# Full expert blocks of a mixture of experts: which operand of the gate and up products is held in TensorE, and which is streamed

## The diff under test

In full blocks the gate and up products now hold the turned tokens and stream the matrix, 256 columns a pass: 8 matmuls a matrix and not 16. The result has the rows of the block on the partitions. VectorE writes the activated product back into `ex_g`, TensorE turns it by two transposes into the free half of the gate's PSUM bank, VectorE copies it to `ex_hT`, and the down product waits for that copy. In mixed pairs the two transposes stand behind the half block's products; in full pairs those of the first block stand behind the second block's gate product, those of the second block behind the first block's down product.

```diff
                 def up(s, bank, w):
 
+                    for t in range(KT):
+                        last = pe.matmul(ps[:, bank, 0:F], xT[:, s, t, :], w[:, t, :], start=(t == 0), stop=(t == KT - 1))
+                    return last
+
+                def turn_h(s, n):
+
+                    pe.wait_ge(m.hm, n)
                     for f in range(FT):
-                        for t in range(KT):
-                            last = pe.matmul(ps[:, bank, f * P:(f + 1) * P], w[:, t, f * P:(f + 1) * P],
-                                             xT[:, s, t, :], start=(t == 0), stop=(t == KT - 1))
-                    return last
+                        last = pe.transpose(ps[:, 4 * s, F + f * P:F + (f + 1) * P], ex_g[:, s, f * P:(f + 1) * P], ident)
+                    last.then_inc(m.ht, 1)
...
                 def down(s, it):
 
                     w2 = expert(s)[2]
-                    pe.wait_ge(m.hm, it * 2 + (s + 1))
+                    pe.wait_ge(m.hc, it * 2 + (s + 1))
...
                     up(s, 4 * s, w1).then_inc(m.g1, 1)
                     after(pe, m.yc, drained)
+                    if s:
+                        turn_h(0, it * 2 + 1)
                     turn_x(1 - s, turn_n, turn_rows)
...
                     up_half()
+                    turn_h(0, it * 2 + 1)
                     turn_x(0, it * 16 + 32)
...
                     down(0, it)
                     pe.wait_ge(m.xc, it * 2 + 3)
+                    turn_h(1, it * 2 + 2)
                     down(1, it)
...
-                    dve.tensor_tensor(ex_hT[:, s].rearrange("p f n -> p (f n)"), ps[:, 1 + 6 * s, 0:F], ex_g[:, s, :], MUL).then_inc(m.hm, 1)
+                    dve.tensor_tensor(ex_g[:, s, :], ps[:, 1 + 6 * s, 0:F], ex_g[:, s, :], MUL).then_inc(m.hm, 1)
+
+                def copy_hT(s, n):
+
+                    dve.wait_ge(m.ht, n)
+                    dve.tensor_copy(ex_hT[:, s].rearrange("p f n -> p (f n)"), ps[:, 4 * s, F:2 * F]).then_inc(m.hc, 1)
...
                     dve.tensor_tensor(half_h, ps[:, 4, P:2 * P], half_g, MUL).then_inc(m.hm, 1)
+                    copy_hT(0, it * 2 + 1)
                     copy_xT(0, it * 2 + 3)
-                    dve.wait_ge(m.ht, it + 1)
+                    dve.wait_ge(m.ht, it * 2 + 2)
                     dve.tensor_copy(half_hT, ps[:, 4, F:F + P]).then_inc(m.hc, 1)
                 for it in full_pairs(dve, split, pairs):
                     copy_xT(1, it * 2 + 2)
                     gate_up(0, it)
+                    copy_hT(0, it * 2 + 1)
                     copy_xT(0, it * 2 + 3)
                     gate_up(1, it)
+                    copy_hT(1, it * 2 + 2)
```

More of the change, by code:

```diff
@@ L1160, in down_half @@
                     w2 = expert(1)[2]
-                    pe.wait_ge(m.hc, it + 1)
+                    pe.wait_ge(m.hc, it * 2 + 2)
                     pe.wait_ge(m.w2[1], it * 16 + 16)
```

## The computation

```python
def swiglu(t, w1, w3, w2):
    return (jax.nn.silu(t @ w1) * (t @ w3)) @ w2     # w1, w3: 1024 x 256, w2: 256 x 1024

def block(acc, inp):
    toks, ws, e = inp
    y = swiglu(hf[toks], w1[e], w3[e], w2[e])
    return acc.at[toks].add((y * ws[:, None]).astype(acc.dtype)), None
...
out = routed + swiglu(hf, ws1, ws3, ws2)
```

## The kernel as it stood

| what | value |
|---|---|
| time, median of 3 | 2754.29 us (2752.41 to 2756.09) |
| profiled execution: own time | 2751.41 us |
| profiled execution: span, mean granted TensorE clock | 2749.6 us, 0.927 |
| PE busy | 2453.7 us (89%) |
| PEld (weight loads, beside PE) busy | 1524.0 us (55%) |
| DVE, ACT, POOL busy | 705.8, 344.2, 439.4 us |
| HBM read and written | 615.76 and 65.59 MB, 248 GB/s over the span |
| chain that ended last | PE 47%, DMA 37% (the adds to `sum_rows` 29%), DVE 7% |
| gate and up products of full blocks, L1134 | 4800 passes, 623.2 us busy |
| turning of tokens, L1127 | 1088 passes, 165.2 us busy |
| down products of full blocks, L1154 | 600 passes, 268.6 us busy |

### One profiled run, no edit

One profiled execution on the slowest core, in us unless ns is written; L12 is line 12 of the kernel. 1 busy time (PEld: TensorE's weight loads), 2 busy tenths in 40 slices (PEclk: granted clock), 3 DMA queues, 4 the chain that ended last, 5 costly groups with the idle time before them and its releaser, 6 DMA issues.

```text
span 2749.6 us, 32606 instructions
## 1 busy us (share of the span) xinstructions
PE 2453.7 (89%) x12043; PEld 1524.0 (55%) x12043; DVE 705.8 (26%) x1296; ACT 344.2 (13%) x533; POOL 439.4 (16%) x586
## 2 busy tenths in 40 slices
PE   4799999999979999999898958759899999999895
PEld 0344444444445676666666823225566666666684
DVE  1404040402134111111111149954511111111112
ACT  1201011111110111111111120022011111111111
POOL 0000000000010222322232200000022222332222
PEclk7799999999969999999999979779999999999998
DMA  9610101111054999999999643411299999999984
GB/s 346 228 61 31 61 31 61 66 62 59 16 185 192 367 339 337 352 356 341 345 345 328 244 167 107 173 62 77 96 369 343 350 343 350 351 356 351 328 294 164
DMA packets 171421, 621.02 MB, mean 226 GB/s; under 512 B 29866, under 2 KB 38494, under 8 KB 135530
## 3 DMA queue, kind: packets, MB, share of 16 engines
q1 hardware_dynamic: 128946, 544.25, 51.8%
q0 software_dynamic: 42432, 76.19, 11.1%
HBM read 615.76 MB, written 65.59 MB: 248 GB/s over the span
## 4 chain that ended last, share of the span: by engine, by line
PE 47%; DMA 37%; DVE 7%; issue 6%; ACT 1%; POOLq 1%; POOL 0%; DVEq 0%; SPq 0%; ACTq 0%
DMA sum_rows<-arena 29%; PE ps L1134 7%; PE ps L985 6%; DMA arena<-u_rows,arena 4%; PE ps L1022 4%; PE ps L993 4%; DVE arena L1653 4%; PE ps L1154 3%; PE ps L1009 3%; DMA ring<-in_mod_w 2%; PE ps L1249 2%; PE ps L964 2%; PE ps L970 2%; PE ps L1061 2%; PE ps L1127 2%
## 5 line engine op out<-in xcount | busy, mean ns | idle before, releaser
L1134 PEld LDWEIGHTS ps<-arena,ring 128*128 128x128 f32 x4800 | 599.1, 207 | 58.5 <-issue 53.8
L1134 PE MATMUL ps<-arena,ring 128*128 128x128 f32 x4800 | 623.2, 293 | 2.7 <-issue 2.7
L700 POOL DMA_INDIRECT sum_rows<-arena x134 | 214.7, 1602 | 882.6 <-DMA sum_rows<-arena 560.2
L1154 PE MATMUL ps<-ring,arena 128*128 128x512 f32 x600 | 268.6, 592 | 0.0
L1127 PE MATMUL ps<-cst,arena 128*128 128x128 f32 (+1 forms) x1088 | 165.2, 292 | 85.6 <-DMA arena<-u_rows,arena 83.1
L1142 PE MATMUL ps<-ring,arena 128*64 128x256 f32 x1888 | 216.8, 382 | 0.0
L1127 PEld LDWEIGHTS ps<-cst,arena 128*128 128x128 f32 (+1 forms) x1088 | 136.3, 196 | 126.8 <-DMA arena<-u_rows,arena 87.5
L1611 DVE COPY arena<-ps 128x512 f32<-128x512 f32 x59 | 40.8, 692 | 606.4 <-PE ps L1127 606.4
L849 ACT ACTIVATE arena<-ps,arena 128x1024 f32<-128x1024 f32 (+1 forms) x134 | 124.0, 926 | 496.1 <-PE ps L1154 331.6
L1154 PEld LDWEIGHTS ps<-ring,arena 128*128 128x128 f32 x600 | 108.8, 190 | 111.4 <-issue 111.4
L689 POOL DMA_INDIRECT arena<-u_rows,arena x140 | 149.6, 1068 | 128.1 <-POOL arena L682 109.3
(11 more groups left out here) (257 smaller groups left out, 1842.7 us busy)
## 6 DMA issues: line engine op xcount, KB each, us to landing
ring<-in_moe_w SPq DMA_DIRECT2D x402, 1024.0 KB, 12.3
ring<-in_mod_w SPq DMA_DIRECT2D x20, 2048.0 KB, 12.9
ring<-in_ret_w_in SPq DMA_DIRECT2D x8, 2048.0 KB, 9.0
ring<-in_conv_w SPq DMA_DIRECT2D x6, 2048.0 KB, 15.9
ring<-in_ret_w_in SPq DMA_DIRECT2D x8, 1024.0 KB, 7.9
ring<-in_ret_w_out SPq DMA_DIRECT2D x4, 2048.0 KB, 7.4
ring<-in_mod_w POOLq DMA_DIRECT2D x8, 1024.0 KB, 15.5
ring<-in_shared_w SPq DMA_DIRECT2D x6, 1024.0 KB, 7.8
```

What stands on the lines that cost most here:

```text
L700: pool.indirect_dma_start(dst, bass.IndirectOffsetOnAxis(ap=idx_col[:, 2 + s:3 + s], axis=0), yb[:, s, 0:W] if halves else yb[:, s, :], No ...
L1134: last = pe.matmul(ps[:, bank, f * P:(f + 1) * P], w[:, t, f * P:(f + 1) * P], xT[:, s, t, :], start=(t == 0), stop=(t == KT - 1))
L1154: last = pe.matmul(ps[:, (5, 2)[s] + half, :], ex_hT[:, s, f, :], w2[:, f, half * W:(half + 1) * W], start=(f == 0), stop=(f == FT - 1))
```

## A guess before measuring

The prediction took DMA engines and the chain of adds to bound mixed pairs, TensorE the 8 full pairs. It summed 2754 + 5 (new wait) - 3 (earlier buffers) = 2756 us, with a range of 2743 to 2768 us.

## Measured

The edit hardly moved the run time (+0.19%).

Over 20 runs of each, run side by side, the kernel with the change took 2757.65 us and the kernel before 2751.45 us (medians). The ratio is 1.0019 (95% interval 1.001 to 1.0028), that is some 5 us longer (3 to 8 us); the two medians lie 6.2 us apart, inside that. One of the 20 runs of the kernel before took 6265.23 us, which hardly moves a median. The profiled execution has a span of 2757.7 us and a mean granted clock of 0.927, as before.

What follows compares the result with a forecast made beforehand.

Steps and rivals of the forecast that it cites:

- The full pairs, 8 of 67, are limited by TensorE, the mixed pairs are not: Mixture-of-experts loops: TensorE is busy all of 20 us in full pairs; DMA engines limit mixed pairs at share 0.97.
- The chain of adds to the sum rows: Mixed pairs, 1200 to 1300 us: the chain of waits is nothing but these adds, one behind the other.
- Streaming the matrix saves as much as the two transposes cost; the sum is nil: One full block on TensorE: 32 passes of 256 columns save 0.3 us, two transposes cost 0.3 us.
- The down product must wait for VectorE's copy, 0.6 us: Second block of a full pair: copy about 0.4 us plus hand-overs about 0.2 us, ahead of its down product.
- The sum for the full pairs, 5 us: The new wait of 0.6 us in 8 full pairs adds 5 us to the kernel.
- 3 us off for weight buffers that come free earlier in the mixed pairs: Mixed pairs: buffers free 0.1 to 0.2 us earlier, worth at most a few us; 3 us taken off.
- The forecast time: Whole kernel: 2756 us predicted, from 2754 us before; chance 0.45 of landing within 0.2%.
- The new wait could lower the clock of the product behind it, 1.6 us in 8 pairs: Full pairs' down product: the wait lowers its clock, kernel at 2768 us; chance of slower overall 0.35.
- The DMA engines' spare 3% could be filled by the earlier release and make the kernel faster: Mixed pairs: filling a third of 0.6 us spare gives 12 us less over 59, 2747 us; chance of faster overall 0.20.
- The 22.2 us a pair: Mixed pairs: the length of a pair, of which over 3 us a changed TensorE load can only shift.

## Afterwards

### Why the prediction was right, and which terms were off

The main cause: in a full pair, the second block's activated rows are turned directly ahead of the down product that needs them, so that TensorE stands still while VectorE copies them out of PSUM. The exposed turning costs 0.79 us in each of 8 full pairs, 6.3 us; what the streaming saves (0.48 us a pair) and what the transposes take by themselves (0.43 us) nearly cancel. With the two transposes moved into the middle of the first block's down product, and nothing else changed, a full pair fell from 23.69 to 22.90 us (22.95 us before the change), and the kernel's ratio to the kernel before fell from 1.0019 (1.001 to 1.0028) to 0.9996 (0.9981 to 1.0011). It is the pairs in the trace that decide it; the intervals of the whole runs just touch.

- *The full pairs, 8 of 67, are limited by TensorE, the mixed pairs are not.* Right. With the change in the mixed pairs alone the ratio was 1.0001 (0.9989 to 1.0013). With it in the full pairs alone a full pair took the whole 23.69 us; the ratio, 1.0011 (0.9997 to 1.0025), doesn't tell it from nil. The chain of adds to the sum rows, which the prediction named for the mixed pairs, is not in the windows that it pointed to, but the chain that ended last bears it out: 99.0% of it from 1200 to 1300 us are these adds.
- *Streaming the matrix saves as much as the two transposes cost; the sum is nil.* Right to 0.05 us a pair, with both terms too large. With the streaming alone, and the turning of the activated rows left out, a full pair fell from 22.95 to 22.47 us, by 0.48 us; with the four transposes put in and their copies hidden, it took 22.90 us, 0.43 us more. The prediction had 0.6 us for each of the two. It read lengths with modelled ends (7.31 us where the start times give 7.14 us), and for the transposes a row behind a wait (eight in 1.29 us, where eight with no wait take 0.89 us from start to start). That the two errors cancel is luck.
- *The down product must wait for VectorE's copy, 0.6 us.* The right mechanism, sized a quarter too small: between the transposes directly ahead of the product and the same ones half a product earlier lie 23.69 - 22.90 = 0.79 us. Of this, 0.68 us is the stretch from the transposes' start to the down product's start, 0.90 us, less the 0.22 us that two transposes take anyway: 0.42 us until the copy starts, 0.42 us of copy, 0.06 us until TensorE goes on. The other 0.11 us is the down product itself, 3.54 us from start to start where the one with no wait takes 3.43 us; why is open. The prediction had the 0.4 us of copy and 0.2 us for the hand-overs (measured 0.26 us), and nothing for the longer product.
- *The sum for the full pairs, 5 us.* It is -0.48 + 0.43 + 0.79 = 0.74 us, in 8 pairs 5.9 us. The measured ratio of 1.0019 is 5 us, with 3 to 8 us in its interval.
- *3 us off for weight buffers that come free earlier in the mixed pairs.* This step is not borne out. In layer 0 the mixed pairs took 21.28 us before and 21.29 us with the change. In layer 1 they took 21.25 and 21.14 us, but 21.16 us also where they were left as before and only the full pairs were changed, so this difference is not the change's. With the streaming alone, where TensorE had least to do, layer 0 took 21.30 us, and TensorE's wait for gathered tokens grew by 15 us (83.1 to 98.0 us), as much as its work shrank. The whole runs don't shut out 3 us: with the change in the mixed pairs alone the interval reaches down to 0.9989, 3 us less. Without this term the sum would have been 5 us slower, the measured size, and the prediction of 2 us slower would have leaned more plainly to slower.
- *The forecast time.* It lies within 2 us of the measured 2757.65 us, and in part by luck: it starts from 2754.29 us for the kernel before, which took 2751.45 us over 20 runs, and it adds 2 us where the change costs some 5 us.
- *The new wait could lower the clock of the product behind it, 1.6 us in 8 pairs.* It did not happen. The granted clock of the windows with full pairs is 1.00 with the waits of 0.52 us in them, and the product behind takes 0.11 us more, not 1.6 us.
- *The DMA engines' spare 3% could be filled by the earlier release and make the kernel faster.* It was not: the share of a stretch of mixed pairs (1200 to 1300 us) is 0.97 before and after, and the mean length of the mixed pairs did not fall by more than its spread. The 22.2 us a pair that the prediction reckoned with is one of the longer pairs; the mean before was 21.3 us.

### What to carry to other kernels

When a result has to be turned before its next use, the transposes are cheap (here 0.11 us each) and the road out of PSUM is not (0.8 us where nothing is put in its way). Put the transposes at a point where TensorE still has other work before it needs the copy: half of the preceding product, 1.72 us, was enough here, and by the measured 0.90 us from the transposes' start to the next product, less their own 0.22 us, I estimate that 0.7 us would do. And before a saving on an engine is counted, ask in which of the loop's bodies that engine sets the length: here in 8 pairs of 67.

### What the runs showed of the hardware

**The cost of a pass beside its columns.** From start to start, at a granted clock of 1.00 (2.4 GHz): 128 columns 7.14 us / 64 = 111.6 ns, 256 columns 6.91 / 32 = 215.9 ns, 512 columns (the 16 passes from 1551.55 to 1558.42 us, the kernel before) 6.87 / 16 = 429 ns. Two passes of 128 columns are 7 ns longer than one of 256, and two of 256 are 2 to 3 ns longer than one of 512 (431.8 and 429.4 ns). So longer streams save 3% from 128 to 256 columns, and less than 1% beyond. The Trainium skill, "TensorE: Matmul & The Clock Gate", section "Wait — 56ns, not 53.3ns?", states a fixed cost of about 2.5 ns for each matmul at the full clock; the 2 to 3 ns agree with it, the 7 ns are more than it would give here.

**The clock after a wait.** In the mixed pairs of both kernels the up product behind the wait for gathered tokens runs now at the full clock, now slower. Two such products with the change, with the turning ahead of them, and the windows on them (the clock is the third value from the end):

```profile
1221.63 1.29 PE L1127 MATMUL ps<-cst,arena 128*128 128x128 f32 x8 [1.75 <-DMA arena<-u_rows,arena]
...
1222.85 3.72 PE L1133 MATMUL ps<-ring,arena 128*128 128x256 f32 x16
```

```profile
1243.05 1.29 PE L1127 MATMUL ps<-cst,arena 128*128 128x128 f32 x8 [2.56 <-DMA arena<-u_rows,arena]
1244.27 5.41 PE L1133 MATMUL ps<-ring,arena 128*128 128x256 f32 x16
```

```profile
1223.00:1226.00 3.00, 3.00 (x15) 2.64 (x16) 0.65 (x1) 0.00 (x0) 0.00 (x0) 1.00 1.06 369
1244.30:1249.30 5.00, 5.00 (x17) 4.11 (x16) 0.69 (x1) 0.00 (x0) 0.00 (x0) 0.66 0.99 325
```

With the clock at 0.66 on the mean, between its two levels of 1.2 and 2.4 GHz, the product took 5.41 us for 3.72 us. After waits of 1.1 to 2.7 us both outcomes occur, so one such row (an up product of 5.46 us behind a wait of 1.67 us in the kernel before) is not the rule. Of the 59 mixed pairs, 25 had a product of over 4 us at this place before, and 29 with the change. What these slow products cost, if anything, no run shows apart; the mean of a mixed pair is 21.1 to 21.3 us in every kernel here.
